# A gate unit's finish moved into the following round, and a ranking begun ahead of a copy, in a two-path decoder kernel

## The edit

On TensorE, `cmp_scores()` and `z_part(0)` change places at the head of the round.

On VectorE the last gate unit of a round is finished in the following one. Its parts become two functions. `win_begin(i)` waits for the exponential of unit 2 and for `prompt_out(1)`, multiplies `zgP[2]` with bank 6, which frees the bank, and then does the denominator and the reciprocal. `win_end(i)` adds `zgP[0]` to the sum, does the gate products and adds `zgP[2]`. In rounds 1 to 7 `win_begin(i - 1)` stands between the normalisation of the compressed probabilities and the window scores, and `win_end(i - 1)` between `m_copy(5)` and `sel_scores(2)`. Round 0 is taken out of VectorE's loop, and behind the loop both are called once for round 7. Before, the product with bank 6 followed the gate products; now it goes ahead of them.

Within rank, `m_copy(3)` moves from ahead of the first comparison to behind the second. The number of instructions and of waits is otherwise the same.

```diff
--- before.py
+++ after.py
@@ -997,8 +997,8 @@
 
 
                 key_pair(0, 0)
+                cmp_scores()
                 z_part(0)
-                cmp_scores()
                 key_pair(0, 2)
                 z_part(1)
                 pe.wait_ge(pv_out, 1)
@@ -1304,9 +1304,35 @@
             dve.wait_ge(vts_out, 2)
 
 
-            PER_MAIN = 28
-            with dve.Fori(0, B) as i:
-                link.enter(i, PER_MAIN)
+            def gate_denominator(i, u):
+
+                dve.wait_ge(gb_full, i * 48 + 16 * (u + 1))
+                v.scalar_tensor_tensor(out=ezm, in0=ezm, scalar=1.0, in1=gbc, op0=ALU.add, op1=ALU.mult).then_inc(gb_used, 1)
+                dve.wait_ge(gb_used, i * 3 + u + 1)
+                link(v.reciprocal(ezm, ezm))
+
+            def gate_products(i, u):
+
+                zs = zS[:, u, bass.ds(i * 2, 2), :]
+                v.tensor_tensor(zgP[:, u], zgP[:, u], ezm[:, :, 0:NP], ALU.mult)
+                v.tensor_tensor(zs, zs, ezm[:, :, NP:NT], ALU.mult).then_inc(zg_out, 1)
+
+            def win_begin(i):
+
+                dve.wait_ge(ze_out, i * 3 + 2 + 2)
+                dve.wait_ge(s_full, i * NSU + NSU + 1)
+                v.tensor_tensor(zgP[:, 2], zgP[:, 2], ps[:, 6, :].rearrange("p (t q) -> p t q", t=2), ALU.mult).then_inc(s_free, 1)
+                gate_denominator(i, 2)
+
+            def win_end(i):
+
+                o = qP[:, bass.ds(i * 2, 2), :]
+                link(v.tensor_tensor(o, o, zgP[:, 0], ALU.add))
+                gate_products(i, 2)
+                dve.wait_ge(zg_out, i * 3 + 3 + 1)
+                link(v.tensor_tensor(o, o, zgP[:, 2], ALU.add))
+
+            def main_step(i, later):
                 st = lambda a, n=1: stat[:, a:a + n]
 
                 def m_copy(n, out, in_):
@@ -1332,13 +1358,8 @@
                 def z_unit(u):
 
                     dve.wait_ge(ze_out, i * 3 + u + 2)
-                    dve.wait_ge(gb_full, i * 48 + 16 * (u + 1))
-                    v.scalar_tensor_tensor(out=ezm, in0=ezm, scalar=1.0, in1=gbc, op0=ALU.add, op1=ALU.mult).then_inc(gb_used, 1)
-                    dve.wait_ge(gb_used, i * 3 + u + 1)
-                    link(v.reciprocal(ezm, ezm))
-                    zs = zS[:, u, bass.ds(i * 2, 2), :]
-                    v.tensor_tensor(zgP[:, u], zgP[:, u], ezm[:, :, 0:NP], ALU.mult)
-                    v.tensor_tensor(zs, zs, ezm[:, :, NP:NT], ALU.mult).then_inc(zg_out, 1)
+                    gate_denominator(i, u)
+                    gate_products(i, u)
 
                 def s_wait(n):
                     dve.wait_ge(s_full, i * NSU + n + 2)
@@ -1364,18 +1385,20 @@
                 negmax(0, msb).then_inc(cexp_in, 1)
                 dve.wait_ge(cexp_out, i + 1)
                 normalise(0, pcm).then_inc(p_ready, 1)
+                if later:
+                    win_begin(i - 1)
                 s_wait(0)
                 v.tensor_tensor(S[:, 0:T], ps[:, 6, 0:T], winmask[:], ALU.add)
                 v.tensor_copy(S[:, T:WIN], ps[:, 6, T:WIN]).then_inc(s_free, 1)
                 dve.wait_ge(s_free, i * NSU + 2)
                 negmax(3, S[:, 0:WIN + NS]).then_inc(wexp_in, 1)
                 m_copy(2, psc, ps[:, 7, 0:NBK])
-                m_copy(3, pcT, ps[:, 7, 0:P])
 
                 s_i = psc[:, 1:1 + MID].unsqueeze(1).to_broadcast([P, MID, MID])
                 s_j = psc[:, 1:1 + MID].unsqueeze(2).to_broadcast([P, MID, MID])
                 v.tensor_tensor(gt, s_i, s_j, ALU.is_gt)
                 link(v.tensor_tensor(eq, s_i, s_j, ALU.is_equal))
+                m_copy(3, pcT, ps[:, 7, 0:P])
                 link(v.tensor_tensor(eq, eq, tri[:], ALU.mult))
                 link(v.tensor_tensor(gt, gt, eq, ALU.add))
                 v.memset(bmask[:, 0:1], 0.0)
@@ -1386,6 +1409,8 @@
                 sel_scores(1)
                 m_copy(4, oS[:, 0, bass.ds(i, 1), :].rearrange("p o c -> p (o c)"), ps[:, 7, 0:H * T])
                 m_copy(5, PTn[0:NS, 1, :], ps[0:NS, 7, 0:P])
+                if later:
+                    win_end(i - 1)
                 sel_scores(2)
                 dve.wait_ge(wexp_out, i + 1)
                 output(6, 2, st(4))
@@ -1449,14 +1474,15 @@
                 dve.wait_ge(m_full, i * NMU + 10 + 1)
                 v.tensor_tensor(zgP[:, 0], zgP[:, 0], two(7), ALU.mult).then_inc(m_free, 1)
                 dve.wait_ge(m_free, i * NMU + 10 + 1)
-                link(v.tensor_tensor(o, o, zgP[:, 0], ALU.add))
-                z_unit(2)
-                dve.wait_ge(zg_out, i * 3 + 3 + 1)
-                s_wait(NSU - 1)
-                v.tensor_tensor(zgP[:, 2], zgP[:, 2], two(6), ALU.mult).then_inc(s_free, 1)
-                dve.wait_ge(s_free, i * NSU + NSU + 1)
-                link(v.tensor_tensor(o, o, zgP[:, 2], ALU.add))
-            link.leave(B)
+
+            main_step(0, False)
+            PER_MAIN = 28
+            with dve.Fori(1, B) as i:
+                link.enter(i - 1, PER_MAIN)
+                main_step(i, True)
+            link.leave(B - 1)
+            win_begin(B - 1)
+            win_end(B - 1)
 
 
             dve.wait_ge(zg_out, B * 3 + 1)
```

## The program it belongs to

```
def nsa_branches(q, qpos, kvc, blk_end, gather_sel, kvw, kwpos):
    p = masked_softmax(q . kvc_k * scale, cmask);   o_cmp = p . kvc_v
    score = where(j <= cur, p.sum(axis=3) + FORCE * forced, NEG)
    _, idx = lax.top_k(score, min(N_SEL, nb))
    p = masked_softmax(q . k_sel[idx] * scale, smask);   o_sel = p . v_sel[idx]
    p = masked_softmax(q . kvw_k * scale, wmask);   o_win = p . kvw_v
    return stack([o_cmp, o_sel, o_win])
def nsa_query(x, pos, g, w_qz, g_q):
    u = rms_norm(x, g) @ w_qz
    z = silu(u[..., HD:4 * HD])          # three gate paths, one a branch
    gate = sigmoid(u[..., 4 * HD:])      # three gates a head
    return q, z * gate
def nsa_out(x, o3, zg, w_out):
    return x + (o3 * zg).sum(branches) @ w_out
```

## Where the time went without the edit

| | |
|---|---|
| median of 3 runs | 1887.68 us (1884.46 to 1890.73) |
| profiled execution | 1883.9 us, of which the span of instructions is 1882.1 |
| granted TensorE clock, mean | 0.974 |
| TensorE busy | 1754.2 us (93%) |
| VectorE, ScalarE, GpSimd busy | 864.7, 690.1 and 1150.7 us |

### Its profile

How to read it: one execution, slowest core, us unless ns; L and a number is a source line. 1 busy time by engine, 2 the same in 40 slices (tenths; PEclk the granted TensorE clock), 3 DMA queues, 4 the chain that set the end, 5 groups by cost and what they waited for, 6 DMA issues and landing times.

```text
span 1882.1 us, 41989 instructions
## 1 busy us (share of the span) xinstructions
PE 1754.2 (93%) x14517; PEld 1633.3 (87%) x14517; DVE 864.7 (46%) x1132; ACT 690.1 (37%) x1299; POOL 1150.7 (61%) x990
## 2 busy tenths in 40 slices
PE   5999999999999989999899798999999998998798
PEld 2999999999999989999799687978787887977698
DVE  4414312421432137245488756566564756566500
ACT  3333333333334334444444232333333332333333
POOL 1566666666666757677468556667565656664565
PEclk9999999999999989999899899999999999999899
DMA  8578878888863437556465576766666675764453
GB/s 244 182 254 258 260 256 256 265 262 261 267 224 123 145 120 253 188 190 207 152 179 155 180 221 186 245 204 203 209 204 211 205 227 178 251 202 148 154 165 107
DMA packets 274469, 385.91 MB, mean 205 GB/s; under 512 B 18711, under 2 KB 210604, under 8 KB 273836
## 3 DMA queue, kind: packets, MB, share of 16 engines
q1 hardware_dynamic: 269226, 375.53, 63.2%
q10 hardware_dynamic: 5156, 9.39, 1.4%
HBM read 375.46 MB, written 25.90 MB: 213 GB/s over the span
## 4 chain that ended last, share of the span: by engine, by line
PE 40%; issue 27%; POOL 27%; DVE 4%; POOLq 1%; ACT 0%; DMA 0%; DVEq 0%; SPq 0%; ACTq 0%
PE ps L664 35%; POOL w_lo L599 26%; PE ps L668 5%; DVE big L1378 1%; POOLq L598 1%; DVE big L1383 0%; DVE big L1248 0%; DVE big L1350 0%; DVE big L1355 0%; DVE big L1379 0%; DVE big L1314 0%; DVE big L1338 0%; POOLq L610 0%; DMA big<-in_w_qz 0%; DVE big L1336 0%
## 5 line engine op out<-in xcount | busy, mean ns | idle before, releaser
L599 POOL TENSOR_TENSOR w_lo<-wring,w_hi 128x512 fp32r<-128x512 f32 x672 | 909.2, 1358 | 449.2 <-ACT w_hi L1509 374.1
L664 PE MATMUL ps<-hn_hi,w_hi 128*128 128x320 f32 x2960 | 951.1, 321 | 58.6 <-DVE hn_lo L1141 29.9
L664 PE MATMUL ps<-hn_hi,w_lo 128*128 128x320 f32 x2960 | 923.3, 312 | 0.0
L664 PE MATMUL ps<-hn_lo,w_hi 128*128 128x320 f32 x2960 | 923.2, 312 | 0.0
L664 PEld LDWEIGHTS ps<-hn_hi,w_hi 128*128 128x128 f32 x2960 | 563.5, 190 | 91.0 <-issue 56.2
L664 PEld LDWEIGHTS ps<-hn_lo,w_hi 128*128 128x128 f32 x2960 | 564.0, 191 | 1.5
L664 PEld LDWEIGHTS ps<-hn_hi,w_lo 128*128 128x128 f32 x2960 | 562.6, 190 | 0.5
L1509 ACT CAST w_hi<-wring 128x512 fp32r<-128x512 f32 x480 | 295.6, 620 | 548.6 <-PE ps L664 543.2
L605 POOL TENSOR_SCALAR w_hi<-wring 128x512 fp32r<-128x512 f32 x128 | 87.2, 682 | 171.6 <-PE ps L664 118.1
L664 PE MATMUL ps<-big 128*32 128x512 f32 (+7 forms) x1216 | 141.0, 385 | 28.4 <-issue 18.3
L317 ACT COPY big<-ps 128x512 f32<-128x512 f32 x160 | 86.9, 588 | 162.7 <-PE ps L668 161.2
(11 more groups left out here) (155 smaller groups left out, 1272.1 us busy)
## 6 DMA issues: line engine op xcount, KB each, us to landing
wring<-in_w_in_a SPq DMA_DIRECT2D x128, 512.0 KB, 5.9
big<-in_cache_kv SPq DMA_DIRECT2D x128, 512.0 KB, 5.5
wring<-in_cache_kv SPq DMA_DIRECT2D x192, 256.0 KB, 3.7
wring<-in_w_qz SPq DMA_DIRECT2D x128, 256.0 KB, 3.9
wring<-in_w_kv SPq DMA_DIRECT2D x48, 512.0 KB, 3.6
wring<-in_w_out_a SPq DMA_DIRECT2D x32, 512.0 KB, 3.4
wring<-in_w_qz SPq DMA_DIRECT2D x32, 512.0 KB, 4.0
wring<-in_state_win SPq DMA_DIRECT2D x64, 256.0 KB, 3.8
```

The costliest lines, as they stand in the source:

```text
L599: nc.gpsimd.tensor_tensor(w_lo[:, h], raw, as_f32(w_hi[:, h]), ALU.subtract).then_inc(split_out, 1)
L664: return nc.tensor.matmul(out, lhsT, rhs, start=start, stop=stop, **kw)
```

## On the chip

New time over old: 0.9836, so faster.

The changed kernel takes 1856.17 us (median of 4 runs, 1852.61 to 1858.66) against 1887.16 us of the kernel before (median of 4, one run more than above). The ratio is 0.9836, 95% interval 0.9815 to 0.9856: 31 us less, where 25 were forecast (1862.5, range 1850 to 1875). The two profiled executions differ less than the medians: 1883.9 and 1858.66 us.

What follows compares the result with a forecast made beforehand. Bound: TensorE's chain of work, 93% busy, with two short holes a round. Terms 16.5 + 2.3 - 2.2 - 0.3 = 16.3 us, plus 8.9 from the clock, 25.2 off 1887.7: 1862.5 us, range 1850 to 1875.

Steps and rivals of the forecast that it cites:

- The bank: VectorE takes up the compressed exponential 6.75 us earlier; TensorE's hole ahead of `scores(0)` shrinks from 3.10 to 0.77 us.
- The chain behind it: On VectorE, STT (1.6 us) and reciprocal (4.15) now precede window scores L1368: 1155.84 against 1155.94, nothing won.
- Rank: On VectorE, L1379 starts 2.36 us earlier without waiting for TensorE's transposition; the hole before `m_bank(5)` stays at 2.0 us.
- Round 0: Hole of 2.3 us gone, 2.2 us lost as `z_part(0)` runs behind the staged query's wait: net 0.1.
- Seven rounds: VectorE's slower chain gains 2.35 us a round, 16.5 us in seven rounds.
- The clock: Fewer low-clock stretches on TensorE give 8.9 us (0 to 13.7); each 3.4 us length costs 1.6; 2.5 lengths stay.
- Nothing queued longer on SyncE: `gload(i,0)` now waits for the STT (1151.6) but was issued only at 1154.84; nothing is queued longer behind it.
- rival (3): Supply becomes the bound: TensorE moves 2.35 us earlier and waits for loads, 16 to 20 us lost: 1885 us, chance 0.07.
- The halves as alternatives: On VectorE's chain, early bank alone brings L1379 2.0 us earlier, rank order alone 2.25; one failing costs 1 to 3 us.
- The signs: TensorE's "issue" wait under 7 us, L1314's about 2.0 in seven rounds, fewer than eight low stretches, rounds 2 to 3 shorter.
- The total: Whole kernel 25.2 us less, 16.3 at an unchanged clock and 8.9 from the clock: 1862.5 us against the median 1887.7.
- the 1.61: Measured STT (L1336) on VectorE beside GpSimd's splits, in us; by the skill page's port lock it would end at 1151.24.

Runs made afterwards that it cites:

- e4_exp_early: Changed kernel with ScalarE's exponential of the compressed scores behind two of the four key copies instead of all four: 1834.26 us, ratio 0.9724.
- e1_rank_only: Kernel before with one edit, `m_copy(3)` moved behind the second comparison of rank: 1859.29 us, ratio 0.9855.
- f4_gate_late: Changed kernel with denominator and reciprocal of the postponed gate unit moved from behind the bank's product to behind `m_copy(5)`: 1921.81 us, ratio 1.0180.
- e2_gate_only: Changed kernel with `m_copy(3)` back ahead of rank, the gate unit still finished in the following round: 1868.17 us, ratio 0.9910.

## Review

### Why the prediction was right

- *The bank.* Forecast: free 6.75 earlier less what goes ahead of it, a hole of 0.77 left. Measured 0.71 in round 1, 0.69 in the mean. The cause named (ScalarE's four key copies) is what `e4_exp_early` removed.
- *The chain behind it.* I had L1368 as far behind the exponential as 7.05 us; it is 6.85 (1147.38 to 1154.23). The STT took 1.45, where I took 1.6 from one row. By what the last section shows, it would have taken 1.1 beside the splits of the earlier trace rows; the splits had moved, so that the 1.6 came out nearly right by luck.
- *Rank.* Forecast: 2.36 from the comparisons, hole 2.0. Measured: from window scores to last copy 10.30 instead of 12.52 us, 2.2 less, and a hole of 1.92 in round 1, 1.73 in the mean. The sum was right, but its terms weren't, and that is luck: the comparisons took 2.2 instead of 3.4 us, and two lines behind them took 0.7 and 0.5 more (L1403: 1.60 instead of 0.92; see below).
- *Round 0.* Its hole is gone, and the exchange cost 1.7 to 1.9 there, 2.2 forecast. The 1.05 us wait that went as well I had not looked at.
- *Seven rounds.* 16.5 forecast; holes of 17.8 us are gone from them.
- *The clock.* 8.9 forecast, 8.7 by difference, some 9.5 by the rounds; the price of a length, 1.6 us, is as forecast. The size is right with some luck: I kept 2.5 low stretches of eight lengths, there are two; but `e1_rank_only` shows six behind a hole that had three before, so that which hole is followed by a low stretch is not settled by its length alone.
- *Nothing queued longer on SyncE.* Right as the change stands, and `f4_gate_late` shows what the limit costs: `gload` 12 us later in the round, and the median is 65.6 us above the changed kernel's. I had given rival (3) for another cause, TensorE running ahead of the loads; that did not happen in any run, not even with rounds of 77.7 us.
- *The halves as alternatives.* For the single halves 2.25 (rank) and 2.0 us a round were forecast. In the holes 2.1 (eight rounds) and 1.9 (seven rounds) were measured, and 2.5 with both, where 2.35 was forecast.
- *The signs.* They came, the last of them roughly: the "issue" entry at 4.8 us, `m_copy(4)`'s at 1.73 a round and none in round 0, two low stretches instead of eight lengths, no DMA and no split among TensorE's waits in the loop, and rounds at the full clock shorter by 2.7 us (82.8 and 80.2 in the mean). The window scores came 6.2 us behind TensorE's arrival at `scores(0)` in round 1, where I had 6.6.
- *The total.* The median came out 6 us lower than forecast: 31.0 us less instead of 25.2. In the traces the gain is 25.3 us, and that this meets the forecast is chance, since the loop began 1.84 later; cut to the loop it is 27.4. The trace of the kernel before is 3.3 us below the median of its four runs, the trace after is 2.5 above that of its four. The runs of each kernel scatter by 6 us, so that a forecast of this size can't be checked more closely by medians.

### What to carry to other kernels

Two fixes that shorten the same chain are worth less than their sum: the rank order's one moved line took away 16.7 us of the holes, the gate unit 13.3, and both 20.1. So follow the chain to its head before adding a second fix. Here the head was one instruction of ScalarE queued behind four copies, the last two of which were needed only later, and moving it ahead of those two was worth 22 us more; but only with the exchange on TensorE, which brought nothing by itself. And a step that is postponed takes along whoever waits for the buffer that it frees: the same postponement gained in one place and cost 65 us against it a few lines later, where the buffer's next load had others queued behind it.

### What the runs showed of the hardware

**VectorE and GpSimd.** The second comparison of rank took 2.18 us in every round before, and its first twin 1.28; after, both took 1.09 in round 1, and the second took 1.50 in the six rounds behind it. The row of before, and GpSimd's split beside it:

```profile
1161.62 2.18 DVE L1378 TENSOR_TENSOR big<-big 128x900 bf16<-128x900 f32 x1
```

```profile
1160.83 2.01 POOL L599 TENSOR_TENSOR w_lo<-wring,w_hi 128x512 fp32r<-128x512 f32 x1
```

The split ends at 1162.84. If the comparison runs its 1.09 us from there, it ends at 1163.93; it ended at 1163.80. The STT in the changed kernel (1148.56, 1.45 us, shortest 0.81) has this beside it:

```profile
1148.05 1.28 POOL L599 TENSOR_TENSOR w_lo<-wring,w_hi 128x512 fp32r<-128x512 f32 x1
```

1149.33 + 0.81 = 1150.14, and it ended at 1150.01. The STT of the earlier trace rows goes the same way (it ended at 1145.20; the split beside it, 1142.92 and 1.59 long, and 0.81 give 1145.32). All three are a wait for the other engine's whole instruction, 0.12 to 0.13 us short. That is what the Trainium skill, "SBUF — State Buffer", section "SBUF: two separate sides", says of the shared ports: whichever comes first holds them for its instruction, and the other blocks. The prediction had left it open whether the 1.61 spoke against this; it agrees with it.

No run here was made to test it, but the ten traces hold many more cases. From 1050 us on they show 410 STTs and comparisons of these two shapes. Of these, 194 began while an instruction of GpSimd had more than 0.3 us to go, and every one of them ended 0.12 to 0.16 us ahead of that instruction's end plus 0.81 or 1.09. Of the other 216, all but eight took their 0.81 or 1.09 us to within 0.16; seven of the eight began within 0.05 us of the start of one of GpSimd's. The reverse holds as well: 333 times one half of a split (0.62 or 1.27 us alone) began while one of VectorE's instructions on 128x640 or 128x900 elements had more than 0.35 us to go, and it ended 0.10 to 0.15 us ahead of the latter's end plus its own length. So the blocked time stands within the duration that the profile gives, and not as idle time ahead of the instruction. A line's duration therefore moves from kernel to kernel with the place of the splits, which makes a sum over single lines worse than one over the whole chain.

**The clock.** With one hole a round of 2.6 us (`e1_rank_only`) TensorE ran at 1.2 GHz for 20.5 us of the loop; with two holes, 0.7 and 1.7 us (after), for 6.8; with 0.7 and 2.3 us (`e2_gate_only`), for 23.9; with one of 0.3 (`e4_exp_early`), for none behind round 0; with waits of 5.6 and 3.2 us a round (`f4_gate_late`), for 81.9. But the length of a hole does not settle it: in `e1_rank_only` a low stretch followed the holes of 2.17 and 2.20 us, and none that of 2.73. Each stretch of 3.4 us made a round 1.6 us longer.
